# Sums of heads' squares by four column groups, roots made once on 512 columns and spread by products of 32 rows

## The diff under test

The sums go into one bank: the ones are 32 columns wide, and each quarter of the heads is summed into its own 32 partitions, by four products that lie in four column groups of the array. The logarithm, mean, exponential, square and refinement are made on those 512 columns. Four further products, each with 32 rows of `head_roots` and a matrix `pick` that takes the first of them, then write the roots of two heads to all partitions of one bank each, and VectorE's scaling pass reads them there. Places in the order of work move: fill tiles are redistributed, the spread stands after 3 fill tiles (keys), after 14 (queries), after the `linear(8, 2)` in `mla` (outputs) and inside the `linear(12, 3)` in two halves with a copy by ScalarE behind each (latent keys). In `inverse` the copy of the high half of TTI moves from ScalarE to VectorE, and two activations move one copy later.

```diff
-MIX_FILL = dict(keys=28, queries=16, decay0=41, ti0=4, level01=10, level02=10, level03=2, level04=2, level05=2,
-                rb0=6, u00=3, state0=2, carry0=5, u10=2,
-                decay1=24, ti1=4, level11=2, level12=2, level13=2, level14=2, level15=2, rb1=6, u01=3, state1=2,
-                carry1=5, u11=2, out=9, out_root=10,
+MIX_FILL = dict(keys_early=3, keys=18, queries=14, decay0=24, ti0=1, level01=10, level02=10, level03=6, level04=6,
+                level05=6, rb0=6, u00=5, state0=3, carry0=5, u10=3, decay1=26, ti1=1, level11=6, level12=6, level13=6,
+                level14=6, level15=6, rb1=6, u01=5, state1=3, carry1=5, u11=3, out=9,
                 key_squares=22, key_root=10, rotation=8, query_sums=3, query_root=5)
-FILL_SUMS = (8, 24)
-OUT_EARLY = (4, 5, 23)
+FILL_SUMS = (8, 12, 12)
+OUT_EARLY = (5, 8, 11, 8)
...
+            def sum_heads(src, bank=4, parts=1, width=2 * T):
+                pe.wait_ge(operands_of_dve, cnt.next("operands_of_dve"))
+                v = src.rearrange("p (g n) t -> p g (n t)", g=4)
+                for n in range(parts):
+                    for g in range(4):
+                        mm = pe.matmul(psum[32 * g:32 * g + 32, bank, 0:width], lhsT=ones[:, 0:32],
+                                       rhs=v[:, g, n * width:(n + 1) * width], start=n == 0, stop=n == parts - 1)
+                mm.then_inc(products_for_act, 1)
+            def spread_roots(bank, groups=range(4), width=2 * T, event=products_for_dve):
+                for g in groups:
+                    rows = slice(32 * g, 32 * g + 32)
+                    mm = pe.matmul(psum[:, bank + g - groups[0], 0:width], lhsT=pick[rows], rhs=head_roots[rows, 0:width],
                                    start=True, stop=True)
+                mm.then_inc(event, 1)
+            def roots_ready():
+                pe.wait_ge(operands_of_dve, cnt.next("operands_of_dve"))
...
-                    square_products(4, own(XB), own(TTI), signals=(products_for_act, products_for_act if s < 5 else products_for_dve), **adds)
+                    square_products(4, own(XB), own(TTI), **adds)
...
             def delta_rule(layer, fill):
+                fill("keys_early")
+                fresh()
+                roots_ready()
+                spread_roots(0)
                 fill("keys")
-                pe.wait_ge(operands_of_dve, cnt.next("operands_of_dve"))
-                fresh()
-                sum_heads(4, sq)
+                sum_heads(sq)
                 fill("queries")
-                pe.wait_ge(roots_read, 4 * layer + 2)
+                roots_ready()
+                spread_roots(0)
...
             def mla(layer, fill):
                 fill("out")
-                head_sums()
-                fill("out_root")
-                pe.wait_ge(roots_read, 4 * layer + 3)
+                sum_heads(sq)
                 linear(8, 2, lambda k: lat[:, 3 + k], burst=True)
+                fresh()
+                roots_ready()
+                spread_roots(0)
+                cnt.seen["bank_free"] += 1
                 fill("key_squares")
-                fresh()
-                pe.wait_ge(operands_of_dve, cnt.next("operands_of_dve"))
-                sum_heads(4, ksq)
+                sum_heads(ksq, 5)
                 pe.matmul(psum[:, 4, 0:T], lhsT=rot, rhs=kr, start=True, stop=True).then_inc(products_for_dve, 1)
                 fill("key_root")
                 at[0] += 2
-                pe.wait_ge(roots_read, 4 * layer + 4)
-                linear(12, 3, lambda k: lat[:, k], tps=12)
+                def first_roots():
+                    roots_ready()
+                    spread_roots(4, (0, 1), event=products_for_act)
+                def last_roots():
+                    pe.wait_ge(operands_of_act, cnt.next("operands_of_act"))
+                    spread_roots(4, (2, 3), event=products_for_act)
+                fresh()
+                linear(12, 3, lambda k: lat[:, k], tps=12, after={2: first_roots, 5: last_roots})
...
-            def roots(nb, scale, dst, squares=None, first=0):
+            def roots(scale, bank=4, width=2 * T):
+                r, m = head_roots[:, 0:width], head_means[:, 0:width]
                 log_and_exp()
                 act.wait_ge(products_for_act, cnt.next("products_for_act"))
+                E(r, psum[:, bank, 0:width], ACT.Ln, bias=epsc[:, 0:1], scale=scale)
+                E(m, psum[:, bank, 0:width], ACT.Identity, bias=epsc[:, 0:1], scale=scale)
                 act.drain()
+                E(r, r, ACT.Exp, scale=-0.5)
                 act.drain()
+                E(head_squared[:, 0:width], r, ACT.Square).then_inc(functions_for_dve, 1)
...
+            def refine_roots(width=2 * T):
+                dve.wait_ge(functions_for_dve, cnt.next("functions_for_dve"))
+                r, m = head_roots[:, 0:width], head_means[:, 0:width]
+                STT(out=m, in0=m, scalar=-0.5, in1=head_squared[:, 0:width], op0=ALU.mult, op1=ALU.mult)
+                D()
+                STT(out=r, in0=m, scalar=1.5, in1=r, op0=ALU.add, op1=ALU.mult).then_inc(operands_of_dve, 1)
...
                 head_squares(layer, 4, 8)
                 convolve(layer, 5)
+                refine_roots()
                 convolve(layer, 6)
                 head_scale(8, 1.0)
...
                 ada_sums(base + 55)
-                inverse_root(sq[:], ms8, rs8)
+                refine_roots()
                 D().then_inc(inputs_for_act, 1)
                 dve.wait_ge(slab_used, base + 58)
                 for j in range(4):
...
-                STT(out=go, in0=qkv[:, 0:8], scalar=C("out_gain"), in1=sq[:], op0=ALU.mult, op1=ALU.mult)
+                STT(out=go, in0=qkv[:, 0:8], scalar=C("out_gain"), in1=spread_of(0), op0=ALU.mult, op1=ALU.mult
+                    ).then_inc(bank_free, 1)
...
                 for n0, n, b in jobs(12, 3, 12):
                     V.tensor_copy(qn[:, n0:n0 + 2] if n0 < 8 else qr[:, n0 - 8:n0 - 6], b).then_inc(bank_free, 1)
-                    if n0 == 0:
-                        inverse_root(rs8, ms8, ksq)
                     if n0 == 6:
                         D().then_inc(inputs_for_act, 1)
+                        dve.wait_ge(functions_for_dve, cnt.next("functions_for_dve"))
                         STT(out=kn, in0=kn, scalar=small[:, GAINS:GAINS + 1], in1=rs8, op0=ALU.mult, op1=ALU.mult)
```

More of the change, by code:

```diff
@@ L99 @@
            lq1=64, lk1=64, lq2=64, lk2=64)
-_CK = dict(ones=128, ident=128, cmask=512, bmask=512, upper=128, levels=7 * 128, rot=128, half=256,
+_CK = dict(ones=128, ident=128, cmask=512, bmask=512, upper=128, levels=7 * 128, rot=128, pick=128,
            freq=1)
@@ L114, in fill_slab @@
     return layer * SLABS_1 + 44 + job + (1 if job > 12 else 0) + (4 if job > 14 else 0)
-assert filled("out_root") == 13 * TPS and filled("key_root") == 15 * TPS and filled("query_root") == 16 * TPS
+assert filled("out") == 13 * TPS and filled("key_root") == 15 * TPS and filled("query_root") == 16 * TPS
 def columns(table):
@@ L193, in K @@
             return kst[:, a:b]
-        ones, ident, upper, rot = K("ones"), K("ident"), K("upper"), K("rot")
+        ones, ident, upper, rot, pick = K("ones"), K("ident"), K("upper"), K("rot"), K("pick")
         level = [kst[:, CK["levels"][0] + P * s:CK["levels"][0] + P * (s + 1)] for s in range(7)]
-        half = [kst[:, CK["half"][0] + P * s:CK["half"][0] + P * (s + 1)] for s in range(2)]
         now = [0]
@@ L267, in build @@
         rs8 = area(TMP + 2048, 8, T)
+        head_roots, head_means, head_squared = (area(TMP + 512 * n, 512) for n in range(3))
         sq4 = area(TMP + 4096, 4, T)
@@ L1234, in _ @@
             early(OUT_EARLY[1])
-            pe.wait_ge(operands_of_dve, cnt.next("operands_of_dve"))
-            sum_heads(2, sq, 4)
+            sum_heads(sq[:, 0:4], width=T)
             early(OUT_EARLY[2])
+            roots_ready()
+            spread_roots(4, width=T)
+            early(OUT_EARLY[3])
             late()
@@ L1253, in _ @@
             fill("mlstm", FILL_SUMS[0])
[L1254 to L1259, removed]
+            sum_heads(sq, parts=2, width=T)
             fill("mlstm", FILL_SUMS[1])
+            roots_ready()
+            spread_roots(4, width=T)
+            fill("mlstm", FILL_SUMS[2])
             pe.wait_ge(memory_moved, 16)
@@ L1447, in mixer @@
                     silu(j - 4)
-                roots(4, 1.0, sq4b, first=4)
+                roots(1.0)
                 in_place(small[:, NEG_EG:NEG_EG + 16], ACT.Exp)
@@ L1453, in mixer @@
                 silu(7)
+                move("keys_early")
                 move("keys")
-                roots(4, 1.0, sq4b)
+                roots(1.0)
                 move("queries")
@@ L1474, in mixer @@
                         take(XB[low, :, low], 0, low)
+                        if g == 0 and s in (2, 3):
+                            silu(8 + s)
                         move(f"level{g}{s}")
@@ L1477, in mixer @@
```

(18 more changed lines are left out.)

46 lines of the change are left out of this document (17 added, 29 removed).

## The program it belongs to

```python
def rms_norm(x, gain):      # x * rsqrt(mean(x*x) + eps) * gain, over the last axis
def l2_norm(x):             # x * rsqrt(sum(x*x) + eps)

# gated delta rule (first stack, both layers; 8 heads of 128)
q, k = l2_norm(q), l2_norm(k)                       # per head
o = rms_norm(gated_delta_rule(q, k, v, g, beta), out_gain) * silu(z)
# latent attention (same layers; 8 heads of 128 + 64 shared columns)
k = rms_norm(concat(k_nope, k_pe), k_norm)          # per head, over 192
# second stack: layer 0 (differential attention, 4 heads of 128), layer 1 (mLSTM, 4 heads of 256)
d_out = rms_norm_2(d_out, subln) * (1 - lambda_init)
h = rms_norm_2(h, head_norm)
```

## The kernel as it stood

| | us |
|---|---|
| median of 3 runs | 2670.17 |
| lowest and highest | 2664.29, 2671.18 |
| the profiled execution, its own time | 2666.76 |
| its span, first to last instruction | 2665.0 |
| TensorE busy in the span | 2624.2 |

### One profiled run, no edit

One profiled execution on the slowest core, in us unless ns is written; L12 is line 12 of the kernel. 1 busy time (PEld: TensorE's weight loads), 2 busy tenths in 40 slices (PEclk: granted clock), 3 DMA queues, 4 the chain that ended last, 5 costly groups with the idle time before them and its releaser, 6 DMA issues.

```text
span 2665.0 us, 42910 instructions
## 1 busy us (share of the span) xinstructions
PE 2624.2 (98%) x17876; PEld 2370.5 (89%) x17876; DVE 1615.0 (61%) x3362; ACT 495.0 (19%) x867; POOL 160.8 (6%) x138
## 2 busy tenths in 40 slices
PE   9999999999999999999999999999999999999998
PEld 7899888778999999888878999988889998888998
DVE  4687665655677778665664666444357752324775
ACT  1011343321000100243431100013110011211000
POOL 0000000000430330000000240000000000000000
PEclk9999999999999999999999999999999999999999
DMA  9887431526446556541345444442334444333442
GB/s 380 313 324 268 157 121 54 201 102 237 169 164 237 201 213 227 212 144 65 127 154 193 159 167 167 158 174 96 126 142 158 159 159 170 123 142 112 158 158 95
DMA packets 74450, 458.95 MB, mean 172 GB/s; under 512 B 8308, under 2 KB 9216, under 8 KB 28176
## 3 DMA queue, kind: packets, MB, share of 16 engines
q1 hardware_dynamic: 73120, 449.34, 46.1%
q0 software_dynamic: 1136, 6.86, 0.7%
HBM read 455.08 MB, written 1.09 MB: 171 GB/s over the span
## 4 chain that ended last, share of the span: by engine, by line
PE 92%; DVE 4%; ACT 1%; DVEq 1%; DMA 1%; issue 1%; ACTq 0%
PE psum L550 20%; PE psum L724 14%; PE psum L782 14%; PE psum L631 9%; PE psum L965 8%; PE psum L830 4%; PE psum L1026 2%; PE psum L607 2%; PE psum L737 2%; PE psum L666 2%; PE psum L653 2%; PE psum L985 2%; PE psum L911 1%; PE psum L842 1%; PE psum L938 1%; DVE aring L1895 1%
## 5 line engine op out<-in xcount | busy, mean ns | idle before, releaser
L550 PE MATMUL psum<-h,ring 128*128 128x256 f32 x1536 | 334.8, 379 | 1.4 <-DVE arena L1869 0.8
L550 PEld LDWEIGHTS psum<-h,ring 128*128 128x128 f32 x1536 | 291.3, 190 | 42.4 <-DVE arena L1869 1.1
L782 PE MATMUL psum<-arena 128*128 128x128 f32 x2112 | 251.3, 276 | 1.9 <-DVE arena L1769 1.9
L782 PEld LDWEIGHTS psum<-arena 128*128 128x128 f32 x2112 | 244.2, 193 | 2.1 <-DVE arena L1769 2.1
L631 PE MATMUL psum<-aring,ring 128*128 128x256 f32 x1088 | 237.3, 379 | 1.7 <-issue 1.7
L965 PE MATMUL psum<-h,ring 128*128 128x256 f32 x1024 | 235.0, 382 | 0.0
L631 PEld LDWEIGHTS psum<-aring,ring 128*128 128x128 f32 x1088 | 205.8, 190 | 29.9 <-issue 2.4
L965 PEld LDWEIGHTS psum<-h,ring 128*128 128x128 f32 x1024 | 190.2, 190 | 28.9 <-issue 3.6
L782 PE MATMUL psum<-arena,ring 128*128 128x128 f32 x1584 | 191.6, 275 | 0.0
L782 PEld LDWEIGHTS psum<-arena,ring 128*128 128x128 f32 x1584 | 184.3, 192 | 0.2
L724 PE MATMUL psum<-arena 128*128 128x128 f32 x1440 | 170.6, 275 | 0.0
(11 more groups left out here) (464 smaller groups left out, 3811.3 us busy)
## 6 DMA issues: line engine op xcount, KB each, us to landing
ring<-wstream SPq DMA_DIRECT2D x349, 1024.0 KB, 4.8
aring<-astream SPq DMA_DIRECT2D x128, 512.0 KB, 4.8
arena<-astream SPq DMA_DIRECT2D x16, 512.0 KB, 18.3
arena<-wstream SPq DMA_DIRECT2D x3, 1024.0 KB, 20.2
arena<-decays POOLq DMA_DIRECT2D x2, 1024.0 KB, 5.0
sq<-decays POOLq DMA_DIRECT2D x2, 1024.0 KB, 5.0
kst<-const SPq DMA_DIRECT2D x1, 1280.5 KB, 9.0
x<-xT SPq DMA_DIRECT2D x1, 1024.0 KB, 4.7
```

Source lines behind the costliest of these rows:

```text
L550: mm = pe.matmul(out, lhsT=tile_at(at[0] % RING, t), rhs=rhs(k), start=k == 0, stop=k == kt - 1)
L782: mm = pe.matmul(out, lhsT=w, rhs=v, start=m == 0 and name in ("M1", "M5", "M3", "M4"), stop=m == NF // 2 - 1, skip_group_check=True)
```

## Expected

TensorE, 98% busy with a list that can't be reordered, was taken as the bound; -11.3 - 4.4 + 3.1 + 11.2 + 3.4 = +2.0 us on 2666.76, with the median 3.4 above, gave 2672 us, range 2666 to 2680.

## Timing with the edit

The changed kernel takes 2671.88 us (median of 12 runs, 2669.18 to 2676.77); the kernel before takes 2667.31 in the same comparison (12 runs, 2663.88 to 2671.61). The profiled execution has an own time of 2673.06 us and a span of 2670.9, which is 5.9 more than the span of before.

What follows compares the result with a forecast made beforehand.

Steps and rivals of the forecast that it cites:

- the three new terms: Added time: wait at the queries' sums +3.1 us, wait in mla +11.2 us, half clock behind it +3.4 us.
- Products: TensorE's sums at 0.99 us and spreads at 1.06 us replace sums of 3.43 us; -11.3 us together.
- the serial rival: The spread's products run one after another, 3.43 us per spread; 20 us more, 2692 us; chance 0.08.
- Waits that go: TensorE's waits at L2391 (1.9 us) and L1469 in the inverse (1.5 us) vanish; -4.4 us with drawn ends.
- Queries' sums: TensorE newly waits for VectorE's squares of the queries, 1.4 us and 1.7 us in the two mixers; +3.1 us.
- The wait in mla: TensorE waits before the outputs' spread for VectorE to empty banks 0 to 3, 6.0 and 5.2 us; +11.2 us.
- The first rival: The mla wait doesn't open because VectorE has emptied the banks by 488.3; 2657.6 us, faster; chance 0.13.
- The clock: After the mla wait TensorE runs 3.4 us at half clock, once per mixer; +3.4 us, bounds 0 and twice that.
- The two faster cases: No mla wait, 2657.6 us, chance 0.13; or halfway, waits of 3.0 us without clock loss, 2663.6 us, chance 0.12.

Runs made afterwards that it cites:

- the first experiment: Changed kernel with 14 of the 22 fill tiles behind the outputs' spread moved ahead of its wait; 2657.92 us, ratio 0.9966 to the kernel before.
- the last experiment: Changed kernel with six tiles moved ahead of the outputs' spread, three to the queries' sums, three dots later; 2650.99 us, ratio 0.9945 to the kernel before.

## Review

### Why the prediction was right, point by point

It said 2672 and no change that can be told; 2671.88 and a ratio of 1.002 came. The mechanism is the one that was forecast; that the time lies so near is luck. Two errors cancel: the forecast stood on a median of 2670.17 for before, which is 2667.31 over 12 runs, 2.9 lower, and the change was +4.6 us by the medians (+5.9 in the profiled spans) instead of +2.0, 2.6 more. Where the difference lies is read from the starts of the same sums in both kernels; those of before, from TensorE's timeline (the end of the first mixer, 542.15, stands in the earlier trace rows):

```profile
306.33 3.60 PE L842 MATMUL psum<-sq,kst 128*128 128x512 f32 x8
...
1135.55 1.88 PE L842 MATMUL psum<-sq,kst 128*128 128x512 f32 x4
...
1371.73 1.06 PE L1175 MATMUL psum<-sq,kst 128*32 128x512 f32 x8
```

| stretch | before | after | difference | forecast |
|---|---|---|---|---|
| start to the keys' sums | 306.33 | 305.24 | -1.1 | 0 |
| first mixer, to its last sums (L1175, L1193) | 235.82 | 239.92 | +4.1 | +2.4 |
| on to the second keys' sums | 593.40 | 595.83 | +2.4 | 0 |
| second mixer | 236.18 | 237.90 | +1.7 | +1.9 |
| the rest of the span | 1293.27 | 1292.01 | -1.3 | -2.3 |

The forecast of a mixer is -4.46 for its products, -2.2 for the waits that go, and its own share of the three new terms (first: 1.4 + 6.0 + 1.7; second: 1.7 + 5.2 + 1.7).

- **Products.** Right: 1.07 us for a spread (forecast 1.06), 1.06 for a half and 306.23 - 305.24 = 0.99 for a set of sums. The four row groups of 32 do run at once, and the serial rival is dead. The Trainium skill ("TensorE: Matmul & The Clock Gate", Part 3) led to an estimate of 1.12 us; the trace has 1.07.
- **Waits that go.** Right in both places. That the copies are shared had no part in it; the fill did it, and the sharing opened the 0.7 us at L1134 instead.
- **Queries' sums.** Right: the keys' scaling starts earlier and the queries' squares with it, but the sums save more still. 1.06 in the view and 0.16 of drawn end are 1.2 us in each mixer, 2.5 in all, where 3.1 was forecast.
- **The wait in mla.** Right in place, cause and size: 495.38 - 489.04 = 6.3 and 1329.96 - (1317.83 + 32x0.218) = 5.2 us, 11.5 where 11.2 was forecast. The first rival is dead, and the first experiment shows what it would have been worth: 2657.92 beside its 2657.6, though with 2.7 us of waits of its own and on the lower time of before.
- **The clock.** The step was right, and **this is the term that was mis-sized**: +3.4 was forecast, from stretches of 3.4 us. Each of the two waits was followed by 6.8 us at 0.50. In the first mixer that costs 0.95 for the spread and 11.62 - 9.59 = 2.0 for the records behind it; in the second 0.95 and 10.76 - 9.59 = 1.2. Together 5.1, halfway from the forecast to its upper bound of 6.8. A third stretch, 596.90 to 603.70, took 6.28/2 = 3.1 us in the profiled execution, where before had a granted clock of 1.00 up to 597 and behind it:

```profile
596.90:603.70 6.80, 6.80 (x33) 6.00 (x32) 1.29 (x2) 0.00 (x0) 0.00 (x0) 1.00 0.09 17
```

This is more than the +2.4 in the third line of the table. It stands behind an idle time of 1.81 us that every kernel has, and of the nine profiled executions only this one fell there, so it isn't shown to be a price of the change. Against that, the stretch at 185.50 isn't there in the profile after, while the one near the start lasts 6.8 us where before had 3.4. All in all TensorE was busy at 0.50 for 22.3 us after and for 6.8 before; half of it is lost, an estimated 11.2 against 3.4. Without this the spans would differ by 5.9 - 7.8 = -1.9 us, where the forecast without its clock term has -1.4: the other terms hold in sum.
- **Left open.** The last line of the table, 1 us less gain than forecast behind the mixers, was not followed up.

The two faster cases, 0.25 together, were given too much: both needed VectorE's copies earlier, and nothing in the change makes them so. What the forecast lacked is in the last experiment: with the order around it mended, the changed kernel is 14 us faster than the one before, and it is that order that gave them back.

### What to carry to other kernels

When work goes out of an engine that never stops, ask what its list meets next: each product that was removed between two dependent steps was also cover, and the time from a result's request to its being ready doesn't shrink with it. Look on the other engine for passes that stand ahead of the needed one without belonging to it (here six dots, the fourth of which waits for memory), and put fill or an earlier place in that engine's list in front of the wait before shortening anything. Count a wait on TensorE at its length and the slow stretch that can follow it: here 5.1 us beside 11.5 of waiting.

### What the runs showed of the hardware

The scatter between runs of one kernel goes with the mean granted clock of the run, which I had not expected. Of 28 runs of before, two had a clock of 0.999 with a median of 2663.99 us, 14 had 0.998 with 2664.68, nine 0.997 with 2666.1, two 0.996 with 2668.18 and one 0.995 with 2670.71; of the changed kernel six had 0.994 with 2671.88 and four 0.993 with 2673.86; all five of the last experiment had 0.998 and lie within 3.1 us. Which short idle time costs a slow stretch differs from one execution to the next. In both mixers of every kernel TensorE idles 1.81 us (1.8 in the earlier trace rows) at the end of the latent attention. Behind it before kept 1.00 in its profiled execution, the changed kernel fell to 0.50 at 596.90, and the kernel with the unread products fell at 1425.20, in the other mixer. The long waits of the changed kernel were followed by 6.8 us at 0.50 in both mixers; the 2.6-us waits left by the split dots were too, once for 3.4 us (492.9 to 496.3) and once for 6.8 (1318.9 to 1325.8). Nor does a long wait always cost 6.8 us: in the kernel with the copies back on ScalarE the wait of 5.0 us in the second mixer was followed by 3.4 us only (1324.5 to 1327.9). What decides between the two lengths was not tried.
